# Joins of the block inverse taken straight from the gram tiles, one filler chain over all heads, and a later slot list for the second expert pair

## What was changed

In the delta layer the products of the first join are split in two 32 x 32 blocks per tile that read the gram tile directly, so that the masked copies `C` and the constants `join` are gone; the first join runs ahead of the turned values; and the units come from one chain over all heads, with two taken at a head's end. In the experts the second pair's last piece is refilled in quarters too. In the routing its slot list is formed behind the first pair's evacuated rows, and its token numbers within the first pair.

```diff
 def recur(h, rest):                     # TensorE
     if h == 0:
         take(rest, 4)
-    pe.wait_ge(s.sil_v, h + 1)
...
+    pe.wait_ge(s.inverse[h % 2], 32 * (h // 2 + 1))
+    pe.wait_ge(s.L, h + 1)
+    for t in range(NT):
+        for n, (to, of) in enumerate(upper):
+            last = pe.matmul(small_join(bank[3][to, :], n, t), k.L[of, h, t, to], V[of, t, of],
+                             start=True, stop=True)
+    last.then_inc(s.X, 1)
+    take(rest, 1)
+    pe.wait_ge(s.sil_v, h + 1)
     for t in range(NT):
         last = pe.transpose(tile(bank[6], t), tile(k.vz[:, h % 2, 0, :], t), k.ident)
     last.then_inc(s.v_turned, 1)
-    pe.wait_ge(s.inverse[h % 2], 32 * (h // 2 + 1))
-    for l in range(JOINS):
-        pe.wait_ge(s.C, JOINS * h + l + 1)
...
     output(NT - 1).then_inc(s.o, 1)
-    take(rest, DC)
+    take(rest, 2 if h < HEADS - 1 else DC)
...
-for h in range(HEADS - 1):
-    recur(h, values_gates(h + 1))
-rest = early_units()
-recur(HEADS - 1, rest)
+rest = itertools.chain(*(values_gates(h + 1) for h in range(HEADS - 1)), early_units())
+for h in range(HEADS):
+    recur(h, rest)
...
-def tokens(h):                          # VectorE, at the end of the head before
-    for l in range(JOINS):
-        dve.tensor_tensor(k.C[:, l, :, :], k.L[:, h, :, :], bcast(k.join[:, l, :], 1, NT),
-                          ALU.mult).then_inc(s.C, 1)
...
+for n, (to, _) in enumerate(upper):
+    last = dve.tensor_copy(small_join(k.X[to, :], n), small_join(bank[3][to, :], n))
+last.then_inc(s.Xs, 1)
+if h:
+    low_output(h - 1)
...
 # experts, TensorE
-    expert_up(pe, k, 0, 1, memory, k.bank[0], s.h1, arrived, first_part=first_part)
+    expert_up(pe, k, 0, 1, memory, k.bank[0], s.h1, arrived, s.quarter if first else None, first_part=first_part)
     if first:
+        pe.wait_ge(r.kept, 2)
+        identify_tokens(pe, k, s, 1, 1, bank=SECOND_IDS)
         identify_weights(pe, k, s, i + 1, i + 1)
...
-pe.wait_ge(r.kept, 2)
-identify_tokens(pe, k, s, 1, 1, bank=SECOND_IDS)
 # experts, VectorE
-build_slots(dve, k, s, 1, 1)
 evacuate_rows(dve, k, s, layer, 0, 0)
 evacuate_rows(dve, k, s, layer, 0, 1)
+build_slots(dve, k, s, 1, 1)
 # loads of the second pair
-    if m == 4:
+    if m in (4, 5):
...
-load_expert_pair(k, layer, 1, load_of(None, 1, (5,)))
```

More of the change, by code:

```diff
@@ L12 @@
 from concourse import mybir
+import itertools
 import numpy as np
@@ L642 @@
 BLOCK = 32
-FIRST_LEVEL = BLOCK.bit_length() - 1
-JOINS = LEVELS - FIRST_LEVEL
+JOINS = LEVELS - BLOCK.bit_length() + 1
 GROUP = 4
@@ L658, in delta_semaphores @@
      s.clip, s.ln, s.rn, s.qkn, s.grams, s.turned, s.dec, s.eg, s.kt, s.L, s.A, s.qg, s.vstep, s.zeroed,
-     s.exported, s.blocks, s.init, s.inv, s.flipped, s.returned, s.C, s.tok, s.v_turned, s.X, s.Xs, s.Y, s.Vs,
+     s.exported, s.blocks, s.init, s.inv, s.flipped, s.returned, s.tok, s.v_turned, s.X, s.Xs, s.Y, s.Vs,
      s.Z, s.Ts, s.kS, s.r, s.u, s.us, s.dS, s.St, s.o, s.osq, s.oss, s.ln_o, s.rn_o, s.og_step, s.og, s.low, s.olow, s.w_late) = (
@@ L663, in delta_semaphores @@
              "gB", "clip", "ln", "rn", "qkn", "grams", "turned", "dec", "eg", "kt", "L", "A", "qg", "vstep",
-             "zeroed", "exported", "blocks", "init", "inv", "flipped", "returned", "C", "tok", "v_turned",
+             "zeroed", "exported", "blocks", "init", "inv", "flipped", "returned", "tok", "v_turned",
              "X", "Xs", "Y", "Vs", "Z", "Ts", "kS", "r", "u", "us", "dS", "St", "o", "osq", "oss", "ln_o",
@@ L718, in delta, with small_join @@
     low, high = slice(0, P // 2), slice(P // 2, P)
-    sides = ((slice(0, P), slice(0, P)), (low, high))
+    upper = [(slice(2 * n * BLOCK, (2 * n + 1) * BLOCK), slice((2 * n + 1) * BLOCK, (2 * n + 2) * BLOCK)) for n in range(2)]
+    def small_join(a, n, t=None):
+        if t is None:
+            return a[:, 0:NT * P // 2].rearrange("p (t n b) -> p t n b", t=NT, n=2)[:, :, n, :]
+        at = t * P // 2 + n * BLOCK
+        return a[:, at:at + BLOCK]
     with nc_block(k) as block:
@@ L849, in recur @@
                 last.then_inc(s.v_turned, 1)
-                pe.wait_ge(s.inverse[h % 2], 32 * (h // 2 + 1))
-                for l in range(JOINS):
-                    to, of = sides[l]
-                    level = FIRST_LEVEL + l
-                    pe.wait_ge(s.C, JOINS * h + l + 1)
[L855 to L858, removed]
-                                         start=True, stop=True)
[L860 to L875, removed]
@@ new lines, in recur @@
+                pe.wait_ge(s.Xs, JOINS * h + 1)
+                for t in range(NT):
+                    for n, (to, _) in enumerate(upper):
+                        last = pe.matmul(small_join(bank[4][to, :], n, t), T[to, t, to], small_join(k.X[to, :], n, t),
+                                         start=True, stop=True)
+                last.then_inc(s.Y, 1)
+                take(rest, 1)
+                if h:
+                    squares_of(h - 1)
+                pe.wait_ge(s.Vs, JOINS * h + 1)
@@ new lines, in recur @@
+                for t in range(NT):
+                    last = pe.matmul(joined(bank[3][low, :], LEVELS - 1, t), k.L[high, h, t, low],
+                                     odd_columns(V[high], LEVELS - 1, t), start=True, stop=True)
+                last.then_inc(s.X, 1)
+                for t in range(NT):
+                    last = pe.transpose(bank[5][low, t * P // 2:(t + 1) * P // 2], V[low, t, low], k.ident[low, low])
+                last.then_inc(s.Z, 1)
+                take(rest, 1)
@@ L876, in recur @@
+                pe.wait_ge(s.Xs, JOINS * h + 2)
+                pe.wait_ge(s.Ts, h + 1)
+                for t in range(NT):
+                    last = pe.matmul(joined(bank[4][low, :], LEVELS - 1, t), T[low, t, low],
+                                     joined(k.X[low, :], LEVELS - 1, t), start=True, stop=True)
+                last.then_inc(s.Y, 1)
+                take(rest, 1)
                 pe.wait_ge(s.tok, 2 * h + 2)
@@ L942, in _ @@
             keep_busy(pe, k, bank[OUT_BANKS[0]])
-            R.free[2], R.free[4] = (s.tok, 2 * HEADS), (s.C, JOINS * HEADS)
+            R.free[2], R.free[4] = (s.tok, 2 * HEADS), (s.X, JOINS * HEADS)
             R.free[3] = R.free[5] = (s.o, HEADS)
@@ L1025, in low_output @@
                 low_square(dve, k, k.osq[:, :], 0).then_inc(s.olow, 1)
-            def tokens(h):
[L1029 to L1032, removed]
-                for l in range(JOINS):
-                    dve.tensor_tensor(k.C[:, l, :, :], k.L[:, h, :, :], bcast(k.join[:, l, :], 1, NT),
-                                      ALU.mult).then_inc(s.C, 1)
-                if h:
-                    low_output(h - 1)
             def decayed_keys(h):
@@ L1062, in recur @@
                 T, V = k.T[:, h % 2, :, :], k.V[:, h % 2, :, :]
[L1063 to L1080, removed]
+                dve.wait_ge(s.X, JOINS * h + 1)
@@ new lines, in recur @@
+                for n, (to, _) in enumerate(upper):
+                    last = dve.tensor_copy(small_join(k.X[to, :], n), small_join(bank[3][to, :], n))
+                last.then_inc(s.Xs, 1)
+                if h:
+                    low_output(h - 1)
+                dve.wait_ge(s.v_turned, h + 1)
+                dve.tensor_tensor(k.vb[:, :, :], four(bank[6][:, :]), bcast(head_of(k.beta, h), 2, P),
+                                  ALU.mult).then_inc(s.tok, 1)
+                decayed_keys(h)
@@ new lines, in recur @@
+                dve.wait_ge(s.Y, JOINS * h + 1)
+                for n, (to, of) in enumerate(upper):
+                    last = dve.tensor_tensor(V[to, :, of], V[to, :, of], small_join(bank[4][to, :], n), ALU.subtract)
+                last.then_inc(s.Vs, 1)
+                dve.wait_ge(s.X, JOINS * h + 2)
+                dve.tensor_copy(k.X[low, :], bank[3][low, 0:NT * P // 2]).then_inc(s.Xs, 1)
+                dve.wait_ge(s.Z, h + 1)
+                dve.tensor_copy(T[low, :, low], bank[5][low, 0:NT * P // 2].rearrange("p (t n) -> p t n", t=NT)).then_inc(s.Ts, 1)
@@ L1081, in recur @@
+                dve.wait_ge(s.Y, JOINS * h + 2)
+                dve.wait_ge(s.Vs, JOINS * h + 1)
+                odd = all_odd_columns(V[low], LEVELS - 1)
+                dve.tensor_tensor(odd, odd, joined(bank[4][low, :], LEVELS - 1), ALU.subtract).then_inc(s.Vs, 1)
                 if h:
@@ L1094, in recur @@
                         conv_v(h + 1, range(2 * t - 2, 2 * t))
-                if h + 1 < HEADS:
-                    tokens(h + 1)
             dve.memset(k.zeros[:, :], 0.0).then_inc(s.zeroed, 1)
@@ L1114, in _ @@
                 keys(h)
-            tokens(0)
+            dve.wait_ge(s.qg, HEADS)
             for h in range(HEADS):
@@ L2405, in arrived @@
             if second and m == 4:
-                pe.wait_ge(s.refilled, 16 * (QUARTERS - 1))
+                pe.wait_ge(s.refilled, 16 * 2 * (QUARTERS - 1))
             slot, time = piece_slot(q, m)
@@ L2540, in refill_first @@
```

(8 more changed lines are left out.)

## What the kernel has to compute

```python
# delta rule: a unit lower triangular system per chunk and head
a = where(strict, beta * kk * decay, 0) + eye
sol = triangular_solve(a, [beta * v, beta * exp(g) * k])
def step(state, xs):
    u = u_t - w @ state
    o = qg @ state + attn @ u
    state = exp(gl) * state + kd.T @ u
...
# experts: rows of one expert, at most a block at a time
hdn = silu(xb @ w1[e]) * (xb @ w3[e])
y = hdn @ w2[e]
out[row_tok] += y * row_w
```

## Baseline

| what | value |
|---|---|
| median of 3 runs | 1713.57 us (1712.71 to 1714.84) |
| profiled execution, its own time | 1712.28 us |
| its span | 1710.5 us |
| TensorE busy | 1671.8 us (98%) |
| VectorE busy | 711.7 us (42%) |
| ScalarE busy | 450.1 us (26%) |
| GpSimd busy | 136.8 us (8%) |
| granted TensorE clock | 0.999 |

### Its profile

One profiled execution on the slowest core, in us unless ns is written; L12 is line 12 of the kernel. 1 busy time (PEld: TensorE's weight loads), 2 busy tenths in 40 slices (PEclk: granted clock), 3 DMA queues, 4 the chain that ended last, 5 costly groups with the idle time before them and its releaser, 6 DMA issues.

```text
span 1710.5 us, 20164 instructions
## 1 busy us (share of the span) xinstructions
PE 1671.8 (98%) x7384; PEld 803.2 (47%) x7384; DVE 711.7 (42%) x1562; ACT 450.1 (26%) x686; POOL 136.8 (8%) x190
## 2 busy tenths in 40 slices
PE   8999999999999999998999999999999999999998
PEld 4555566644334434343355564555344343434343
DVE  6778555514334334342333113356243343434241
ACT  6666133312001010101034616652110101001020
POOL 0035610000000000000000101100000000000000
PEclk9999999999999999999999999999999999999999
DMA  9122332387999999999991011049899999999951
GB/s 293 53 85 61 98 87 74 112 347 258 424 426 426 427 427 426 428 428 426 421 355 50 1 54 53 1 198 372 351 428 426 426 428 426 427 428 428 425 218 44
DMA packets 90218, 481.59 MB, mean 282 GB/s; under 512 B 22816, under 2 KB 40096, under 8 KB 63136
## 3 DMA queue, kind: packets, MB, share of 16 engines
q1 hardware_dynamic: 85536, 472.16, 68.2%
q0 software_dynamic: 4608, 8.40, 1.4%
HBM read 476.86 MB, written 12.06 MB: 286 GB/s over the span
## 4 chain that ended last, share of the span: by engine, by line
PE 63%; DMA 10%; SPq 2%; DVE 1%; ACT 1%; issue 0%; POOL 0%; POOLq 0%; DVEq 0%
PE bank L2269 20%; PE bank L2306 11%; DMA ring<-in_w 9%; PE bank L2778 6%; PE bank L2251 6%; PE bank L1584 5%; PE bank L1422 2%; SPq L2567 2%; PE bank L1459 2%; PE bank L2148 1%; PE bank L1837 1%; PE bank L1594 1%; PE bank L372 1%; PE bank L1462 1%; PE bank L2280 1%; PE bank L1610 0%
## 5 line engine op out<-in xcount | busy, mean ns | idle before, releaser
L2269 PE MATMUL bank<-ring,xT 128*64 128x512 f32 x2040 | 459.9, 597 | 15.4 <-DMA ring<-in_w 14.0
L2200 DVE TENSOR_TENSOR H<-H,bank 128x512 f32<-128x512 f32 x240 | 154.0, 683 | 290.1 <-PE bank L2251 290.1
L2269 PEld LDWEIGHTS bank<-ring,xT 128*64 128x64 f32 x2040 | 139.8, 136 | 278.4 <-issue 259.8
L2306 PE MATMUL bank<-ring,sg 128*64 128x512 f32 x1008 | 223.4, 595 | 1.1 <-DMA ring<-in_w 0.6
L2306 PEld LDWEIGHTS bank<-ring,sg 128*64 128x64 f32 x1008 | 70.4, 137 | 130.4 <-issue 124.5
L771 PE MATMUL bank<-ring,ring 128*128 128x512 f32 x256 | 129.1, 600 | 0.0
L2778 PE MATMUL bank<-ring,ring 128*128 128x512 f32 x256 | 110.5, 592 | 0.0
L2360 ACT ACTIVATE sg<-bank 128x512 f32<-128x512 f32 x32 | 19.1, 597 | 342.5 <-PE bank L2280 342.5
L2251 PE MATMUL bank<-high,Sb 128*128 128x512 f32 x240 | 106.8, 445 | 0.0
L2190 DVE SCALAR_TENSOR_TENSOR low<-bank,weight_now,high 128x512 fp32r<-128x512 f32 x60 | 45.1, 751 | 135.5 <-ACT high L2371 132.4
L734 PE MATMUL bank<-ring,ring 128*128 128x512 f32 x224 | 98.4, 592 | 0.0
(11 more groups left out here) (359 smaller groups left out, 1997.2 us busy)
## 6 DMA issues: line engine op xcount, KB each, us to landing
ring<-in_w SPq DMA_DIRECT2D x174, 2048.0 KB, 27.7
ring<-in_w SPq DMA_DIRECT2D x18, 1024.0 KB, 38.4
ring<-in_w_heads SPq DMA_DIRECT2D x15, 1024.0 KB, 5.1
ring<-in_w SPq DMA_DIRECT2D x18, 512.0 KB, 7.9
ring<-in_w_ple_gate SPq DMA_DIRECT2D x4, 2048.0 KB, 24.7
ring<-in_w SPq DMA_DIRECT2D x4, 1536.0 KB, 8.7
ring<-in_w_kv SPq DMA_DIRECT2D x3, 2048.0 KB, 19.9
ring<-in_b_w_q SPq DMA_DIRECT2D x3, 2048.0 KB, 19.7
```

The costliest lines, as they stand in the source:

```text
L2200: dve.tensor_tensor(out, out, k.bank[6 + j % 2][:, :], ALU.add).then_inc(s.added, 1)
L2269: last = pe.matmul(out[e * SLOTS:(e + 1) * SLOTS, :], k.xT[:, at, e * SLOTS:(e + 1) * SLOTS], rows, start=(at == 0), stop=(at == DC - 1))
L2306: last = pe.matmul(k.bank[2 + n][e * SLOTS:(e + 1) * SLOTS, :], k.hT[:, c, e * SLOTS:(e + 1) * SLOTS], w[:, e, :], start=(c == 0), stop=(c ...
```

## On the chip

Change in run time: +0.51%.

The changed kernel takes 1722.67 us (median of 5 runs, 1721.68 to 1724.17) against 1713.57 us before: ratio 1.0051, 95% interval 1.0037 to 1.0064. It is slower by 9.1 us. The profiled spans are 1720.9 and 1710.5 us, 10.4 us apart.

What follows compares the result with a forecast made beforehand. TensorE was taken to bound the head loop, always finding a projection matmul while waiting. From 1713.6: +14.4 convolution waits, -1 head 0, -3 products, -2 small waits, -2 experts, giving 1720 us, range 1711 to 1727.

Steps and rivals of the forecast that it cites:

- The wait itself: Head loop: TensorE would stand 2.06 us for the next head's convolution in each of heads 0 to 6, 14.4 us in all.
- The claim that nothing stands beside the wait: Head loop: TensorE would have no other work during the 2.06 us waits, so all 14.4 us would count.
- Head 0 running dry: End of head 0: with one chain it no longer runs out of units, a gain of about 1 us.
- 3 us from the small products: First join: products shrink to 32 x 32 but double in number, a gain of perhaps 3 us over both steps.
- 2 us from small waits: Joins: small waits of TensorE close, a gain of about 2 us.
- Routing and experts, about -2 us together: Experts: slot list leaves the first rows' way, at most 1.1 us; quartered second refill cuts weight waits; together about 2 us.
- The way to "not slower": Small products overlap on the array, closing more joins; convolution lands before its waiter in most heads: 1708 us; faster 0.15, same 0.10.

## Afterwards

### Why the prediction held, and where a term did not

**The main cause.** The changed kernel is slower because TensorE now waits 2.04 us in each of heads 0 to 6 for the convolution of the next head; in the head loop of the kernel before, the trace shows three waits, 1.6 us together, all at the end of head 0 and the start of head 1. Units are the projection matmuls that TensorE takes one at a time, as filler work, between dependent steps. In the change all of them come from one chain, and head 0 takes four ahead. So in each head the unit behind the last state product is already the first of the head after next, and it may not overwrite its bank before VectorE has made the last two taps, which VectorE begins only after the same chunk's remainder. The trace has seven such waits, 14.3 us. Cutting the lead from four units to two, and nothing else, took the kernel from 1722.67 to 1708.52 us; the chain alone, put into the kernel before, raised it from 1713.09 to 1731.07 us (with some falls of the clock in it, told in the last section).

**The wait itself.** Forecast were 2.06 us in each of seven heads, 14.4 us; measured were 2.04 us and seven. Its price in a head is a little higher: 23.83 us with a lead of four against 21.56 with two, 2.27 us, or 15.9 us over seven. The unit starts 2.43 us behind the state product in place of 0.22, which is 2.21 us later, and the product behind it follows after 0.93 us in place of 0.86; the profile counts its 2.04 us only from the modelled end of the state product.

**The claim that nothing stands beside the wait.** The prediction gave TensorE no other work meanwhile. It held: the update product behind the unit in TensorE's queue had its operand 243.61 - 242.02 = 1.6 us before the unit started, and did not start. So a wait asked for by a filler held up the dependent work behind it.

**Head 0 running dry, about 1 us.** With a generator of 16 units for each head, head 0, which takes four ahead, has none left at its end; the chain was to save that. In the changed kernel with the generators put back, head 0 took 19.09 us with 12 units inside it; with the chain and a lead of two it took 21.56 us with 16. Four units are 4 x 0.86 = 3.4 us, so the dry end cost 19.09 + 3.4 - 21.56 = 0.9 us. In the kernel before, the same working with the chain alone gives 1.6 us: head 0 took 20.17 us, and 24.23 with four units more and one wait for the convolution, which cost 24.45 - 22.20 = 2.25 us in the steady heads. The term held, if a little small against the kernel before.

**The joins, 3 us from the small products and 2 us from small waits.** The sum came out near, its parts did not. Steady heads fell from 22.20 us to 21.56 without the wait, 0.64 us each, which would be 5.1 us if all eight gained alike; with the generators put back, the delta layer as a whole ended 396.79 - 393.28 = 3.5 us earlier, with 2.6 us of waits of the second join in it (0.44, 0.83 and 1.31 us in heads 0 to 2). The products alone gave more. In the kernel before, a step of the first join (L858, L872) occupied TensorE for 0.82 us, its successor's start less its own:

```profile
241.31 0.60 PE L848 MATMUL bank<-consts,vz 128*128 128x128 f32 x4
241.74 1.00 PE L858 MATMUL bank<-ring 128*128 128x64 f32 x8
242.56 0.50 PE L69 MATMUL bank<-sq_high,ones_r 128*128 128x512 f32 x1
```

With 32 x 32 products it took 0.37 (263.71 - 263.34 in the kernel with a lead of two): two steps in eight heads, 16 x 0.45 = 7.2 us in place of 3. The small waits that were to close had hardly been there: the kernel before shows a single wait in its joins, 0.58 us in head 1, and the changed kernel shows two, 0.44 and 0.72 us. What the products gained beyond the 0.64 us of a head, about 0.3 us, went to the steps beside them: 0.96 us from one pair of unit records to a transpose with a 32 x 32 step ahead of the pair (263.71 to 264.67), where 0.86 us was usual between full-size matmuls; 1.81 us for two units ahead of such a step in place of 1.72; 0.53 us for the four transposes ahead of one (264.67 to 265.20) in place of 0.43 (241.31 to 241.74). The Trainium skill, page "TensorEngine Tiling (Array Packing)", section "Key Properties", says that changing the tiling mode drains TensorE; the trace agrees, with about 0.1 us at such a change.

**Routing and experts, about -2 us together.** The second pair's slot list was to leave the way of the first rows, and the second refill in quarters was to start the weight stream earlier. This term missed. The wait for evacuated rows did shrink, 1.1 to 0.7 us, and the routing stages were shorter by 0.45 and 0.19 us. But the expert stages gained nothing: they took 444.57 us after against 444.39 in layer 0, and 443.60 against 442.05 in layer 1, and the waits for weights rose from 14.0 to 15.3 us. The three variants that keep the new refill (per-head generators, leads of two and three) have 444.8 to 445.4 and 443.4 to 444.1 us there, the kernel before with the chain alone 443.7 and 442.7. So routing and experts together lost 1.1 us where the prediction had them gain two. The stream did start a little earlier: in the first 24 us behind layer 0's first expert matmul it moved 357 GB/s in place of 346, about 0.26 MB more, worth 0.6 us at its later 426 GB/s (an estimate from these rows). Why the stage does not end earlier for it, and which of the changes to these stages costs the rest, was not tried and stays open.

**The sum.** 1720 us was forecast, 1722.67 measured. By the profiled spans the loss is 10.4 us where 6.4 was forecast. Of the 4.0 us between them, 3.1 are routing and experts and 1.5 the full price of the wait, less 0.6 for head 0; that the joins add nothing to the gap is partly luck, as the larger gain of the products made up for waits that were not there to close. The way to "not slower" by which the convolution would land before its waiter did not occur in any head.

### What to carry to other kernels

Filler work is free only while its own waits are already met: when a generator of fillers is let run ahead, count at which step it crosses into the next producer's data, and read from the timeline when that data is ready. Here a lead of four crossed 2.04 us too early, with ready work behind it in the same queue, and cost some 14 us, while a lead of two crossed behind the head's last output and made the same change 0.33% faster than the kernel before. Where a change has several parts, price the queue order apart from the arithmetic: here the rest of the change had gained 2.9 us (1710.20 against 1713.09 us with the generators put back), which the queue order hid.

### What the hardware showed that was not expected

The same 2.04 us wait was sometimes followed by a fall of TensorE's clock. In the kernel before with nothing but the chain added, windows of the trace (span, busy TensorE, granted clock, DMA share, GB/s) around one of the waits, which ended at 219.83 us:

```profile
218.00:220.00 2.00, 0.17 (x1) 1.00 0.00 0
220.00:222.00 2.00, 2.00 (x9) 0.80 0.00 0
222.00:224.00 2.00, 2.00 (x6) 0.50 0.91 251
224.00:226.00 2.00, 2.00 (x6) 0.85 1.02 195
226.00:228.00 2.00, 2.00 (x16) 1.00 0.80 284
```

and the timeline there:

```profile
219.83 1.10 PE L772 MATMUL bank<-ring,ring 128*128 128x512 f32 x2 [2.04 <-DVE ring L960]
220.76 0.38 PE L898 MATMUL bank<-ring 128*128 128x128 f32 x2
...
221.64 1.92 PE L772 MATMUL bank<-ring,ring 128*128 128x512 f32 x2
223.35 0.63 PE L886 MATMUL bank<-ring,ring 128*128 128x128 f32 x2
```

The clock fell to 0.50 (1.2 of 2.4 GHz) about 1.4 us after work had resumed; the windows with 0.80 and 0.85 are those in which it changed. The unit's pair then took 223.35 - 221.64 = 1.71 us to the next start instead of 0.86. It happened at two of the seven waits; those two heads took 26.12 us where the others took about 24.45, 1.67 us each, 3.3 us in all. This execution took 1728.60 us where 1727 were expected, so the falls are more than its whole excess; for that kernel's slower executions, up to 1732.09 us, no such windows are on record. The changed kernel has the same seven waits, and in its profiled execution the granted clock was 1.00 in every 20 us stretch of the head loop. What decides between the two was not tried. The Trainium skill, page "TensorE: Matmul & The Clock Gate", section "What's actually happening", states that the clock has two levels and depends on how busy the engine has been; the rows agree on the two levels, with 0.50 and 1.00.
